# A hybrid decoder step on one core: norm factors moved from inputs to products, the first norm taken per token, the latent stage reordered

**Profile.** The page is one execution under the profiler, slowest core; times in us unless marked ns, Lnnn a source line. Parts: engine busy times, 40 slices in busy tenths (PEclk is TensorE's granted clock), DMA queues, the critical chain, the costliest instruction groups (busy, mean ns, idle before and its releaser), DMA issues.

```text
span 1699.9 us, 28268 instructions
## 1 busy us (share of the span) xinstructions
PE 1592.7 (94%) x12316; PEld 813.4 (48%) x12316; DVE 426.1 (25%) x864; ACT 303.6 (18%) x547; POOL 88.5 (5%) x147
## 2 busy tenths in 40 slices
PE   4999899999979998869999999999999999999993
PEld 3647669999955666643333333333333333333331
DVE  2223435544333542241111111111111111111113
ACT  1102224443301232101111111111110111101102
POOL 2001100001031200000000000000000000000001
PEclk9999899999989999969999999999999999999997
DMA  9903524443941207419999999999999999999982
GB/s 260 337 0 59 91 59 152 142 130 99 259 143 43 63 1 289 174 38 378 389 393 386 393 389 393 394 388 396 393 382 395 382 395 394 382 396 391 382 322 93
DMA packets 216830, 448.02 MB, mean 264 GB/s; under 512 B 11013, under 2 KB 45386, under 8 KB 216714
## 3 DMA queue, kind: packets, MB, share of 16 engines
q1 hardware_dynamic: 207450, 425.82, 69.1%
q0 software_dynamic: 7984, 19.91, 4.7%
q10 hardware_dynamic: 1280, 0.54, 0.2%
HBM read 436.01 MB, written 10.22 MB: 263 GB/s over the span
## 4 chain that ended last, share of the span: by engine, by line
PE 90%; DVE 4%; DMA 2%; issue 2%; SPq 1%; ACT 1%; POOL 0%; POOLq 0%; ACTq 0%; DVEq 0%
PE bank L918 34%; PE bank L921 11%; PE bank L432 10%; PE wide L921 6%; PE bank L436 4%; PE bank L437 3%; PE bank L438 3%; PE bank L872 2%; PE bank L615 2%; PE wide L948 2%; PE bank L753 1%; PE wide L445 1%; PE bank L471 1%; DMA arena<-in_g_q 1%; PE bank L771 1%
## 5 line engine op out<-in xcount | busy, mean ns | idle before, releaser
L918 PE MATMUL bank<-mring,arena 128*32 128x512 f32 x4032 | 638.9, 594 | 1.1 <-DVE arena L1429 1.1
L919 PE MATMUL bank<-mring,arena 128*32 128x512 f32 x1344 | 634.5, 594 | 0.0
L918 PEld LDWEIGHTS bank<-mring,arena 128*32 128x32 f32 x4032 | 159.6, 110 | 372.5 <-issue 364.1
L921 PE MATMUL bank<-mring,arena 128*32 128x512 f32 x1792 | 233.2, 592 | 0.0
L1716 ACT ACTIVATE arena<-bank 64x512 f32<-64x512 f32 x56 | 33.3, 594 | 735.1 <-PE bank L921 735.1
L436 PE MATMUL bank<-ffparts,wpart 128*128 128x288 f32 (+1 forms) x528 | 159.0, 301 | 4.8 <-DVE ffparts L995 4.2
L437 PE MATMUL bank<-ffparts,wpart 128*128 128x288 f32 (+1 forms) x528 | 156.3, 296 | 0.0
L438 PE MATMUL bank<-ffparts,wpart 128*128 128x288 f32 (+1 forms) x528 | 155.7, 295 | 0.0
L919 PEld LDWEIGHTS bank<-mring,arena 128*32 128x32 f32 x1344 | 142.6, 110 | 0.0
L1456 DVE TENSOR_TENSOR arena<-arena,bank 64x512 f32<-64x512 f32 x56 | 38.0, 679 | 351.9 <-ACT arena L1718 351.9
L921 PEld LDWEIGHTS bank<-mring,arena 128*32 128x32 f32 x1792 | 58.2, 110 | 134.6 <-issue 134.6
(11 more groups left out here) (357 smaller groups left out, 1330.4 us busy)
## 6 DMA issues: line engine op xcount, KB each, us to landing
mring<-in_w_gate_m SPq DMA_DIRECT2D x112, 1024.0 KB, 13.8
mring<-in_w_up_m SPq DMA_DIRECT2D x112, 1024.0 KB, 14.3
mring<-in_w_down_m SPq DMA_DIRECT2D x112, 1024.0 KB, 13.8
ring<-in_w_in_a SPq DMA_DIRECT2D x6, 2048.0 KB, 23.7
ring<-in_w_down_d SPq DMA_DIRECT2D x8, 1344.0 KB, 6.9
ring<-in_w_gate_d SPq DMA_DIRECT2D x5, 2048.0 KB, 8.2
ring<-in_w_up_d SPq DMA_DIRECT2D x5, 2048.0 KB, 8.2
ring<-in_cache_ckv SPq DMA_DIRECT2D x40, 128.0 KB, 2.1
```

What stands on the lines that cost most here:

```text
L918: pe.matmul(oX[strip(q), :], x[:, c, strip(q)], wA[c], start=(first and c == 0), stop=(last and c == 1))
L919: pe.matmul(oX[strip(3), :], x[:, c, strip(2)], wB[c], start=(first and c == 0), stop=(last and c == 1))
L921: ins = pe.matmul(oY[strip(q), :], x[:, q // 2, strip(q % 2)], wB[q // 2], start=first, stop=last)
```

**Old kernel.**

| what | value |
|---|---|
| median of 3 runs | 1702.47 us |
| profiled execution, its span | 1701.45 us, 1699.9 us |
| TensorE matmul busy | 1592.7 us (94%) |
| VectorE, ScalarE, GpSimd busy | 25%, 18%, 5% |
| mean granted TensorE clock | 0.964 of full |
| weight split of the dense layer, mean of one | ScalarE 1403 ns, VectorE 1663 ns |
| granted clock, 260 to 400 us (dense layer) | 1.00 |
| granted clock, 483 to 517 us (latent products) | 0.83 to 0.84 |

**Task.**

```python
def rms_norm(x, g):
    xf = x.astype(jnp.float32)
    y = xf * lax.rsqrt(jnp.mean(xf * xf, axis=-1, keepdims=True) + EPS)
    return (y * g.astype(jnp.float32)).astype(x.dtype)

# layer 0
proj = rms_norm(x, g_norm) @ w_in                 # q, k, v, o, gates of the mLSTM
x = x + (sigmoid(o) * rms_norm(h, g_head)) @ w_out
xn = rms_norm(x, g_ffn)                           # dense_swiglu, D_FF = 2752
x = x + (silu(xn @ w_gate) * (xn @ w_up)) @ w_down

# shared latent and layer 1
ckv, kr = split(rms_norm(x, g_kv) @ w_dkv, [256])
ckv, kr = rms_norm(ckv, g_ckv), rope(kr, pos)
cq = rms_norm(rms_norm(x, g_norm_b) @ w_dq, g_q)
q = (cq @ w_uq).reshape(B, T, 8, 128 + 64)
q_lat = einsum('bthn,chn->bthc', q_nope, w_uk)
...
```

**Modification.** The first norm is computed on x in token form: ScalarE squares and sums along the free axis, VectorE scales the tokens by their factor, and the scaled tokens are transposed as well as the plain ones. The eight loads of gains go to ScalarE's queue, the constants are loaded in two parts, and the state loads wait for the gate products. The two gate products write partitions 0 and 32 of one bank, alternately. The v products of the 32 sample tokens run in four column groups and are folded by one more product. In the dense layer and in the latent's down product the inputs are scaled by the gain alone; the token's factor multiplies the products. In the latent stage the three query products are spread between rotation, sums of squares and key transposes. Squares are added on VectorE, and one product by ones is left for each of two norms.

```diff
# TensorE
+            def sum_added(k):
+                if k > 1:
+                    pe.wait_ge(S["std_ready"], k - 1)
+                pe.wait_ge(S["sq_added"], k * (DC - 1))
+                pe.matmul(bank[7][:, 0:T], ones, sqsum[k - 1], start=True, stop=True).then_inc(S["ss_full"], 1)
...
-            sum_squares(0, DC, xn, 0)
+            for m in range(DC):
...
+                for t0, tn, tt in TOK:
+                    ins = pe.transpose(bank[4 + m % 4][:, t0:t0 + tn], xs_tok[0:tn, tt, m * P:(m + 1) * P],
+                                       ident[0:tn, 0:tn])
+                ins.then_inc(S["xs_full"], 1)
...
-            product(bank[4][0:H, 0:T], [(wg[:, k, 0:H], xn[:, k, :]) for k in range(DC)])
-            product(bank[5][0:H, 0:T], [(wg[:, k, H:2 * H], xn[:, k, :]) for k in range(DC)]).then_inc(S["gates_full"], 1)
+            for k in range(DC):
+                pe.matmul(bank[4][0:H, 0:T], wg[:, k, 0:H], xn[:, k, :], start=(k == 0), stop=(k == DC - 1))
+                ins = pe.matmul(bank[4][32:32 + H, 0:T], wg[:, k, H:2 * H], xn[:, k, :], start=(k == 0), stop=(k == DC - 1))
...
-                for t0, tn, tt in TOK:
+                for k0 in range(0, DC, 4):
+                    for q in range(4):
+                        ins = pe.matmul(bank[6 + n][q * TS:(q + 1) * TS, :], xn[:, k0 + q, TP:T], w[:, k0 + q, :],
+                                        start=(k0 == 0), stop=(k0 == DC - 4))
+                ins.then_inc(S["vs_full"], 1)
+                for t0, tn, tt in TOK[0:2]:
...
+                pe.wait_ge(S["vp_ready"], n + 1)
+                o = out_d()
+                done_d(pe.matmul(o[0:TS, :], c("fold"), vparts[n], start=True, stop=True))
...
-            sum_squares(1, DC, xn, DC)
...
+                    if f == 0 and h == 0:
+                        sum_added(1)
...
-            sum_squares(2, DC, xn, 2 * DC)
...
+                for k in range(DC):
+                    if m == 0:
+                        pe.wait_ge(S["xn_ready"], DC // 2 + DC + k + 1)
+                    ins = pe.matmul(o[0:rows, 0:T], w[:, k, m * P:m * P + rows], xn[:, k, :], start=(k == 0), stop=(k == DC - 1))
                 done_d(ins, "dkv" if m == CT else None)
+                if m == 0:
+                    sum_added(2)
...
+            down_q(0)
             pe.wait_ge(S["gd_free"], GD_CQ)
             pe.matmul(bank[4][0:ROPE, 0:T], c("rot", ROPE), rtmp[0], start=True, stop=True).then_inc(S["rot_full"], 1)
+            sum_squares(3, CT, ckvT, 2 * DC)
+            down_q(1)
...
+            down_q(2)
...
# VectorE
+            for half in range(2):
+                for t0, tn, tt in TOK:
+                    part = slice(half * CW, (half + 1) * CW)
+                    ins = v.tensor_scalar(xs_tok[0:tn, tt, part], xtok[0:tn, tt, part], cols[0:tn, tt:tt + 1], None, ALU.mult)
+                ins.then_inc(S["xs_made"], 1)
...
             for m in range(DC):
                 add_residual(m)
+                v.wait_ge(S["gd_free"], n_gd[0])
+                v.tensor_scalar(xn[:, m, :], xT[:, m, :], gain("g_ffn_d", m), None, ALU.mult).then_inc(S["xn_ready"], 1)
+                if m:
+                    split_x(m - 1)
+                if m >= 2:
+                    add_square(0, m - 1)
                 if m in (0, 1, 5):
                     f_split(min(m, 2))
...
+            def finish(m):
+                o = in_d()
+                v.tensor_tensor(xn[:, m, :], o[:, 0:T], stdv(1), ALU.mult).then_inc(S["gd_free"], 1)
+                v.wait_ge(S["gd_free"], n_gd[0])
+                link(v.tensor_tensor(xT[:, m, :], xT[:, m, :], xn[:, m, :], ALU.add))
+                v.tensor_scalar(xn[:, m, :], xT[:, m, :], gain("g_kv", m), None, ALU.mult).then_inc(S["xn_ready"], 1)
+                if m >= 2:
+                    add_square(1, m - 1)
...
             for h in range(len(FHALF)):
                 if h >= STAGES:
                     f_split(h)
+                if h == 2:
+                    v.wait_ge(S["std_ready"], 1)
+                    link(v.reciprocal(stdv(1), stdv(1)))
+                if h % 2 == 0 and 2 <= h < FGU + 1:
+                    for f in (h - 2, h - 1):
...
+                        v.tensor_tensor(sg[f % 3][0:rows, :], o[0:rows, 0:T], stdv(1)[0:rows, :], ALU.mult).then_inc(S["ga_free"], 1)
...
+            v.wait_ge(S["std_ready"], 2)
+            link(v.reciprocal(stdv(2), stdv(2)))
             for m in range(CT):
                 o = in_d()
-                free_d(v.tensor_copy(raw[:, m, :], o[:, 0:T]))
+                free_d(v.tensor_tensor(raw[:, m, :], o[:, 0:T], stdv(2), ALU.mult))
+            normalise(2, DC, xT, "g_norm_b", hn, "xn_ready", first=False)
# ScalarE
+            for t0, tn, tt in TOK:
+                ins = a.activation(xs_tok[0:tn, tt, :], xtok[0:tn, tt, :], ACT.Square, accum_out=cols[0:tn, tt:tt + 1])
...
-                        a.activation(sg[f % 3][0:rows, :], o[0:rows, 0:T], ACT.Silu).then_inc(S["ga_free"], 1)
+                        a.wait_ge(S["ga_free"], n_ga[0])
+                        a.activation(sg[f % 3][0:rows, :], sg[f % 3][0:rows, :], ACT.Silu).then_inc(S["sg_ready"], 1)
```

More of the change, by code:

```diff
@@ L81 @@
     GROWS += _rows
-CONSTS = [("ident", P), ("ones", P), ("pmask", P), ("smask", (NB // 4) * TS), ("cos", T), ("sin", T),
-          ("rot", ROPE), ("bsel", NB), ("eps", 1), ("one", 1)]
+CONSTS = [("ident", P), ("ones", P), ("eps", 1), ("one", 1), ("pmask", P), ("smask", (NB // 4) * TS), ("cos", T), ("sin", T),
+          ("rot", ROPE), ("bsel", NB), ("fold", TS)]
+CFIRST = 2 * P + 2
 GB = 4
@@ L173, in build @@
         oT = area(5400, DC, T)
+        vparts = [area(5400 + CW * n, CW) for n in range(2)]
         Ke = area(7704, 3, H * DK)
@@ L282, in build @@
             xs_stored idx_made xgt_full y_stored acc_ready
-            dchain achain fin_sq fin_ready outs""".split()
+            dchain achain fin_ready outs""".split()
         S = {n: sem(n) for n in names}
@@ L451, in _ @@
             pe.transpose(bank[4][:, 0:GROWS], Dh[0][0:GROWS, 0:P], ident[0:GROWS, 0:GROWS]).then_inc(S["gt_full"], 1)
+            def sum_added(k):
+                if k > 1:
+                    pe.wait_ge(S["std_ready"], k - 1)
+                pe.wait_ge(S["sq_added"], k * (DC - 1))
+                pe.matmul(bank[7][:, 0:T], ones, sqsum[k - 1], start=True, stop=True).then_inc(S["ss_full"], 1)
             pe.wait_ge(S["ld_x"], 48)
             for m in range(DC):
-                if m >= 2:
-                    pe.wait_ge(S["x_ready"], m - 1)
+                if m >= 4:
+                    pe.wait_ge(S["x_ready"], m - 3)
                 for t0, tn, tt in TOK:
-                    ins = pe.transpose(bank[m % 2][:, t0:t0 + tn], xtok[0:tn, tt, m * P:(m + 1) * P],
+                    ins = pe.transpose(bank[m % 4][:, t0:t0 + tn], xtok[0:tn, tt, m * P:(m + 1) * P],
                                        ident[0:tn, 0:tn])
                 ins.then_inc(S["x_full"], 1)
-            sum_squares(0, DC, xn, 0)
+            pe.wait_ge(S["gt_ready"], 1)
+            for m in range(DC):
+                if m % 4 == 0:
+                    pe.wait_ge(S["xs_made"], m // 4 + 1)
+                if m >= 4:
+                    pe.wait_ge(S["xn_ready" if m % 2 else "xna_ready"], (m - 4) // 2 + 1)
+                for t0, tn, tt in TOK:
+                    ins = pe.transpose(bank[4 + m % 4][:, t0:t0 + tn], xs_tok[0:tn, tt, m * P:(m + 1) * P],
+                                       ident[0:tn, 0:tn])
+                ins.then_inc(S["xs_full"], 1)
             pe.wait_ge(S["x_ready"], DC)
@@ L500, in _ @@
                 w = wview(name, DC, CW)
-                for t0, tn, tt in TOK:
-                    o = out_d()
-                    ins = product(o[0:tn, :], [(xn[:, k, t0:t0 + tn], w[:, k, :]) for k in range(DC)])
-                    done_d(ins, name if tt == 2 else None)
+                for k0 in range(0, DC, 4):
[4 more added lines that the diff above has]
+                for t0, tn, tt in TOK[0:2]:
+                    o = out_d()
+                    ins = product(o[:, :], [(xn[:, k, t0:t0 + tn], w[:, k, :]) for k in range(DC)])
+                    done_d(ins, name if tt == 1 else None)
+                pe.wait_ge(S["vp_ready"], n + 1)
+                o = out_d()
+                done_d(pe.matmul(o[0:TS, :], c("fold"), vparts[n], start=True, stop=True))
                 if n == 0:
@@ L658, in _, with down_q @@
                 o = out_d()
-                ins = product(o[0:rows, 0:T], [(w[:, k, m * P:m * P + rows], hn[:, k, :]) for k in range(DC)])
+                for k in range(DC):
+                    if m == 0:
+                        pe.wait_ge(S["xn_ready"], DC // 2 + DC + k + 1)
+                    ins = pe.matmul(o[0:rows, 0:T], w[:, k, m * P:m * P + rows], xn[:, k, :], start=(k == 0), stop=(k == DC - 1))
                 done_d(ins, "dkv" if m == CT else None)
-            pe.wait_ge(S["xn_ready"], 4 * DC)
+                if m == 0:
+                    sum_added(2)
```

(136 more changed lines are left out.)

47 lines of the change are left out of this document (27 added, 20 removed).

**Outcome.** The kernel now needs 3.1% less time.

| | before | changed |
|---|---|---|
| median of the runs | 1703.22 us (1701.76 to 1708.64, 4 runs) | 1652.35 us (1650.11 to 1653.03, 4 runs) |
| ratio of the times | | 0.9693, 95% interval 0.967 to 0.9717 |
| span of the profiled execution | 1699.9 us | 1651.5 us |
| TensorE matmul busy | 1592.7 us | 1568.8 us |
| VectorE busy | 426.1 us | 442.1 us |

The kernel is 50.9 us faster; the two profiled spans differ by 48.4 us, as the profiled execution of the changed kernel is its slowest. The time is 2.4 us above the 1650 us forecast and inside its range, 1636 to 1666.

The account below looks back on a forecast made before the run. TensorE was taken to bound the kernel, by its queue's standing at stage starts and its matmul passes issued. Savings 17 + 4 + 9 + 11 + 15 = 56 us, less 4 kept back, gave 1650 us, range 1636 to 1666.

Parts of the forecast that it names:

- The start: Kernel start up to the k product: k product expected at about 18 us instead of 34.96, 17 us less.
- the norm per token: Kernel start: norm taken while x is in token form; with the load changes, part of the 17 us, not sized separately.
- Side by side gate products: Gate products: 32 passes, 7.9 us; two column groups side by side save 4 us.
- the v chunks: Both v chunks: sample-token passes, 7.5 us each, become about 2 us plus 1 us for the fold; 9 us saved.
- The expert products that these passes were sized by: Basis for the v column groups: expert products, 4032 in 638.9 us, though one takes 594 ns.
- The dense entry: Dense layer entry, 247.45 to 260.23: TensorE does only 3.89 us of sums; some 2 us left, 11 us saved.
- The extra scaling on VectorE: Dense loop: the added scaling of products should hide, as VectorE's queue has slack there.
- The feared way to slower: Dense gate's PSUM bank, freed behind VectorE's weight split: 22 stalled halves bring back 77 us, giving 1727 us; slower 0.02.
- The latent stage: Latent stage, 472.70 to 526.71, 54.0 us: 36 us of products and waits counted at full clock; 15 us credited.
- That discount: Latent stage: 15 us credited rather than 18, since the clock was under full here.
- The 4 us kept back: Reserve taken off the sum of 56 us, for chains that the shorter v stage uncovers.
- later stages were to move forward only: Stages behind the latent stage: only move forward, with no gain or loss counted.

**Why the prediction was right in the whole, and which terms were not.**

The main cause of the 50.9 us is that TensorE, which sets the end, stands less at the entries of three stages and issues fewer passes one after the other. With one part at a time put back, the kernel lost 10.8 us (order of the first loads), 1.6 (first norm per token), 15.0 (gates and sample tokens of v in column groups), 8.4 (dense factor on the products), 9.6 (latent factor on the products) and 3.9 (order of the latent stage): 49.3 us together.

- The start was forecast 17 us earlier, by early loads and by the norm per token. The k product started 11.1 us earlier and ended 9.8 us earlier. The last gain landed 8.6 us earlier, so the mis-sized step is the norm per token: the forecast needed some 8 us of it, out of the 17 between the gains' landing and the k product. That stretch is 17.1 us in the kernel before, 16.1 with the norm over features alone put back into the changed kernel, and 14.6 in the changed kernel, so the norm gave 1.5 us. A second set of 24 transposes, 6.9 us, stands where the sums of squares, the root, the reciprocal and the first scaling stood. With the token norm alone put back the kernel took 1653.99 us; with the load order alone put back, 1663.14. The chain of waits of the kernel before had the price of the first set, 24 transposes in 6.88 us, ahead of the sums that a second set would replace:

```profile
18.33 6.88 PE bank L457 x24
25.21 6.47 PE wide L445 x16
```

- Side by side gate products were forecast to save 4 us and saved 3.9; the v chunks were forecast at 9 and gave 8.2, the 16 passes of sample tokens now 1.85 us in the first chunk and 2.33 in the second. With the old form of both put back that stretch was 12.0 us longer. The expert products that these passes were sized by, 4032 in 638.9 us, are three of the four column groups there; the fourth, 1344 passes with 634.5 us busy, ran in the same time, so a pass came to about 0.12 us, where the 4032 alone give 0.16.
- The dense entry was forecast at 11 us and gave 10.55, in part by luck. The reason given for it, that TensorE did only 3.89 us of sums in 12.8, was not so: it was busy for 8.36, as 18 passes of the first tile ran there while their inputs arrived. In the changed kernel no entry is left, where 2 us had been allowed, but the dense layer takes 214.7 us where 212.5 followed the entry before, and the two errors cancelled. The extra scaling on VectorE hid, as forecast: with the factor put back on the inputs the dense products took 217.0 us. The feared way to slower, in which TensorE would wait in each of 22 halves of the dense weights for a bank freed behind the weight split (77 us), did not come: TensorE was busy for 214.43 of the layer's 214.70 us.
- The latent stage was counted as 36 us at full clock and took 36.75, at a granted clock of 0.98. From this count 18 us follow, and 17.3 were saved; the forecast took only 15, because the clock was under full there. That discount had no ground once the waits were filled: the granted clock was 0.85 behind the 10.3 us entry wait, and 1.00 without it, and 4.3 of the 17.3 us are shorter products (14.2 us each for the latent and the q products before, 28.4 together; 12.0 and 12.1 after).
- The 4 us kept back for chains uncovered by the shorter v stage did not come: mLSTM and output products were 1.9 us shorter, and no run here shows why.
- All behind the latent stage took 3.2 us longer, though later stages were to move forward only. The change does not show as its cause: this part took 1171.4 to 1175.6 us in the six kernels with one part put back, 1173.2 before and 1176.4 in the changed kernel. The 32 passes that turn the sample tokens' attended latent into values, ahead of the attention's output product, took 6.84 us instead of 4.46, at a granted clock of 0.52 instead of 0.82; in those six kernels they took 3.77 to 5.72.

In the profiled executions the start fell 7.2 us short of its forecast, gates, v and dense layer 1.4 together, and the last part was 3.2 us longer; the latent stage gave 2.3 more than forecast, mLSTM and output products 1.9, and the reserve of 4 was not needed. These leave 3.6 us. That the median came within 2.4 us of the forecast is thus in part luck: the total is better than its terms.

The chain of waits of the kernel before, at these 32 passes:

```profile
672.22 4.46 PE bank L432 x32
```

and of the changed kernel:

```profile
620.19 6.84 PE bank L438 x32
```

**What to carry to other kernels.**

A per-token norm factor commutes with the products: scale the inputs by the gain alone, start the products, and multiply the factor in where the result is evicted anyway; here that freed 10.3 us in front of the latent products and 6.9 us in front of the dense ones. Before replacing a chain of work at a stage's entry, cost the new chain by rows of the same operation, as a second set of transposes took back most of what the token norm saved. Look first at the load that the first instruction waits for: loads of a few KB landed 8.6 us sooner from another queue, with the state loads moved behind them; which of the two did it is not shown. Products of few columns that stood in turn are worth placing side by side: 16 passes went from about 7 us to 1.85 or 2.33, with 0.98 for the fold.

**What the runs showed of the hardware that was not expected.**

The first passes of the k product took up to 849 ns and the later ones 405, though the profile gives this stretch a granted clock of 1.00. The changed kernel by source line, the k product (duration in ns as least, median and most; first and last start in us):

```profile
L492 PE MATMUL bank<-xn,ring x64: 405/407/849, 23.7 to 40.5; 128*128 128x288 f32 x64
```

and the kernel before:

```profile
L471 PE MATMUL bank<-xn,ring x64: 406/406/481, 35.0 to 50.3; 128*128 128x288 f32 x64
```

So 1.3 us of what the earlier start won were paid in the k product. The slow passes look like passes at the lower of the clock's two levels, 1.2 and 2.4 GHz. Where a granted clock of 0.50 is on record, from 483 to 484 us of the kernel before, the same kind of pass took up to 819 ns, and a weight load 337 ns instead of 190; the first weight loads of the k product took up to 338. The recorded levels of this trace begin at 26.5 us, so the 1.00 shown for the time before is not a record. The Trainium skill, "TensorE: Matmul & The Clock Gate", section "What's actually happening", says that the throttled level, 1.2 GHz, is the default and that activity releases it; the trace agrees in the factor of 2.1 between the first passes and the later ones.

What would avoid the slow passes stays open. In the changed kernel TensorE had done only transposes before this product, in the kernel before it had also done the 16 passes of sums by ones. But with the norm over features put back, sums included, the k product still took 17.45 us, its longest pass 688 ns, with a granted clock of 0.50 on record from 25.8 to 29 us.

The column groups of the first v chunk overlapped almost fully: 16 passes of 512 columns in 1.85 us, against 13.93 / 32 = 0.435 us for each full-width pass in turn, so 7.0 us for 16. In the second chunk they took 2.33 us at a granted clock of 0.76. The Trainium skill, "TensorEngine Tiling (Array Packing)", section "Key Properties", says that tiles operate independently and can run matmuls in parallel; the trace agrees, with a ratio of 3.8 for four groups in the first chunk.
